# Start of a one-core decoder step: fewer filler transposes, another load order, first chunk ahead of the weight splits

## The chip, the cores and the metric

The kernel runs on one core of one Trainium2 chip. The metric is the device time of one launch in microseconds (us). Before the change it is 1370.39 us, the median of three runs (1368.74 to 1370.82).

The engines' names in the rows: PE is TensorE (PEld its weight loads), DVE is VectorE, ACT is ScalarE, POOL is GpSimd, SP is SyncE, which issues DMAs only. A q behind a name (SPq, POOLq) is the engine's instruction queue.

## The reference, cut to what matters

One inference step of a two-layer decoder trunk. A prompt group (512 tokens) and a sample group (8 sequences of 4 tokens) share all weights, so the kernel works on 544 columns, the last 32 of them the sample's. Only the first norm and the first projection matter here:

```
def ada_terms(c, w, b):
    return jnp.split(jax.nn.silu(c) @ w + b, 6, axis=-1)
def modulate(h, shift, scale):
    return h * (1.0 + scale[:, None, :]) + shift[:, None, :]
...
for layer in range(DEPTH):
    sh1, sc1, g1, sh2, sc2, g2 = ada_terms(c, w_ada[layer], b_ada[layer])
    h = modulate(rms_norm(x, norm_g[layer, 0]), sh1, sc1)
    if layer % 2 == 0:
        q, k, v, bg, cg, xin = jnp.split(h @ w_in_ab[i], splits, axis=-1)
        ...   # block-sparse attention, short convolution, output projection, residual
    else:
        ...   # gated MLP over chunks of 128
    h = modulate(rms_norm(x, norm_g[layer, 1]), sh2, sc2)
    x = x + g2[:, None, :] * (jnp.square(jax.nn.relu(h @ w_ff1[layer])) @ w_ff2[layer])
```

`w_ada` is 1024 x 6144 and `w_in_ab` 1024 x 3072 in layer 0, all float32. The whole step reads some 190 MB.

## The kernel before

**Tiling.** The activations are kept transposed: a chunk is 128 of the 1024 model channels by 544 tokens, so `x` has 8 chunks (KC = 8). A weight panel is 1024 x 256 floats (1 MB) and goes to one of two slots of `raw`. A unit is 128 output columns. For float32 accuracy each operand is split in two parts: ScalarE copies a unit's weights to a rounded high part (`split_hi`, line 623), VectorE subtracts it from the original (`split_lo`, line 996), and the normed activations are split in the same way. A unit then costs, for each chunk, six matmuls of 272 columns (`products`, line 1610): high x high, high x low, low x high, in two column halves. Everything from about 37 us to the end is such matmuls, one after another on TensorE.

**Order.** There is no scheduler: each engine's program is written out by hand, and semaphores order the engines. A semaphore wait stands in an engine's program at a place, and all that is written behind it waits too. DMAs are issued by SyncE (x, vectors, weight panels, key pages) and by GpSimd (the conditioning weights `w_ada`, value pages).

**The start**, which the change edits:

1. SyncE issues, in this order: the conditioning rows and the identity, `x` (four loads of 512 KB and one of 128 KB), the vector rows `vec_rows` (biases `b_ada`, `norm_g`, `conv_w`; 140 rows of 512 bytes, semaphore `vec_in`), the first weight panel (`load_panel`, `raw_in[0]`), and later the second. GpSimd issues sixteen loads of 512 KB of `w_ada` (`ada_first` 8, `ada_second_a` and `_b` 4 each), and further ones once TensorE has used the first.
2. TensorE turns the conditioning rows, runs 64 transposes of the identity whose result nobody reads (line 1714, "filler"), and waits for `x_in`. It then transposes x chunk by chunk (lines 1720, 1721), VectorE copies each chunk out (line 1156).
3. TensorE waits for `vec_in` and transposes the vector rows (lines 1723, 1724). Behind that wait stand the matmuls on the first `w_ada` half (`half_products(0)`, line 1695), between them the matmuls that spread the 1/rms of each token (lines 1728, 1729, from `x_diag`, line 1161), 16 fillers (line 1733), the turn of the product (`half_turn`, line 1707) and 40 fillers (line 1736).
4. VectorE forms shift and scale (`adaT` line 1172, `amod` line 1181) for chunks 0 to 3. For each chunk: `front` x * rstd on VectorE (line 1060), the modulated prompt columns on ScalarE (line 720), the 32 sample columns on GpSimd in two instructions (lines 455 and 458, `norm_apply`), the high part on ScalarE (line 724) and the low part on VectorE (`back`, line 1065, semaphore `h`).
5. TensorE does units 0 and 1 together, chunk by chunk (`pair`), once both low weight parts are there (`lo_done` 2) and chunk k is there (`h` k + 1). Ahead of chunk 3 it does `half_products(1)`, ahead of chunk 4 the second turn and two more chunks of `w_ada`.

Of the kernel before, what the change touches and what calls it, by code (L numbers as in the profile page):

```python
# [24 lines left out]
SEQ = 512  # L25
# [18 lines left out]
def trunk_kernel(nc, a, out):  # L44
# [133 lines left out]
    with ctx:  # L178
# [139 lines left out]
        def _(sp):  # L318
# [6 lines left out]
            sp.dma_start(xs_tok[:, :], a["x_sample"].rearrange("b t n -> (b t) n")).then_inc(x_in, 16)  # L325
            sp.dma_start(vec_rows[0:96, :], a["b_ada"].rearrange("l (c n) -> (l c) n", n=128)).then_inc(vec_in, 16)
            sp.dma_start(vec_rows[96:128, :], a["norm_g"].rearrange("l s (c n) -> (l s c) n", n=128)).then_inc(vec_in, 16)
            sp.dma_start(vec_rows2[:, :], a["conv_w"].rearrange("l w (c n) -> (l w c) n", n=128)).then_inc(vec_in, 16)

            def load_panel(p, slot, src, wait=True):  # L330
# [3 lines left out]
                sp.dma_start(raw[:, slot, :, :], src).then_inc(raw_in[slot], 16)  # L334

            def two_panels(p, view, col, rows=None):
                for s in range(2):
                    src = view[:, :, ds(col + 256 * s, 256)] if rows is None else view[:, ds(rows, KC), ds(col + 256 * s, 256)]
                    load_panel(p + s, s, src)

            load_panel(0, 0, panel["in_ab"][:, :, 0:256], wait=False)
            sp.wait_ge(ada0_in[5], 32)
# [80 lines left out]
        def _(pool):  # L423
# [20 lines left out]
            def norm_apply(nn, chunks=range(KC)):  # L444
# [3 lines left out]
                for c in chunks:  # L448
                    if nn == 0 and c == 4:
                        pool.wait_ge(s["mod"], 2)  # L450
                    pool.wait_ge(s["u"], c + 1)
# [23 lines left out]
            load_first(1)  # L475
            norm_apply(0, range(4))
            pool.wait_ge(ada_used, 8)
            for k in (2, 3):
                load_first(k)
            norm_apply(0, (4, 5))  # L480
            for k in (4, 5):
# [132 lines left out]
        def _(act):  # L614
# [97 lines left out]
            def apply_chunk(nn, c):  # L712
                s = norm[nn]
                sh = SHIFT[nn]
                if nn == 0 and c == 4:
                    act.wait_ge(s["mod"], 2)
                act.wait_ge(s["u"], c + 1)
# [28 lines left out]
            act.wait_ge(half_pe, 1)  # L746
            A(ada_sb[:, 0:256], AP[:, 0:256], ACT.Copy).then_inc(half_cp, 1)
            split_hi((0, 0))
            split_hi((0, 1))
            for c in range(4):  # L750
                apply_chunk(0, c)
# [237 lines left out]
        def _(dve):  # L989
# [164 lines left out]
            for c in range(KC):  # L1154
                dve.wait_ge(pe_x, c + 1)
                V.tensor_copy(x[:, c, :], G[c % 2][:, 0:NTOK]).then_inc(x_cp, 1)
                if c == 4:
                    dve.wait_ge(c_in, 48)
                    dve.wait_ge(x_sq, 7)
                    for tt in range(5):  # L1160
                        V.tensor_scalar(x_diag[:, tt, :], ident[:, :], x_ss[:, 2, tt:tt + 1], None, ALU.mult).then_inc(x_dg, 1)
# [23 lines left out]

            half_turn(0)
            dve.wait_ge(norm[0]["rs"], 2)
            front(0, 0)
            front(0, 1)
            split_lo((0, 0))  # L1190
            back(0, 0)
            split_lo((0, 1))
# [3 lines left out]
            front(0, 5)  # L1196
            half_turn(1)
            for c in range(4, KC):
                if 5 < c + 1 < KC:
# [398 lines left out]
        def _(pe):  # L1598
# [113 lines left out]
            pe.wait_ge(dve_c, 3)  # L1712
            for _ in range(64):
                tr(ST[:, 1, 128:256], ident[:, :], ident[:, :])  # L1714
# [16 lines left out]
            pe.wait_ge(x_cp, KC)  # L1731
            for _ in range(16):
                tr(G[1][:, 896:1024], ident[:, :], ident[:, :])
            half_turn(0)
            for _ in range(40):
                tr(G[1][:, 896:1024], ident[:, :], ident[:, :])
# [431 lines left out]
```

## Time and profile before

| | |
|---|---|
| median of three runs | 1370.39 us |
| the profiled execution, its own time | 1368.23 us |
| its span (first to last instruction) | 1366.6 us |
| TensorE busy | 1340.5 us, 98% of the span |
| VectorE, ScalarE, GpSimd busy | 659.5, 465.1, 192.5 us |
| share of the chain that ended last on TensorE | 93% |
| first matmul of a unit starts | 37.03 us after the span's start |

The span and the profiled execution's own time differ by 1.6 us. Times in the rows count from the span's start. A busy TensorE is not TensorE at its peak: the fillers count as busy as well. The chain of waits goes back from the last instruction, at each step to what released it; time ahead of 37 us is on it as much as time behind it.

### The profile page before, as it was taken

What the parts mean: (1) busy time and instruction counts of PE and PEld (TensorE: products, weight loads), DVE (VectorE), ACT (ScalarE), POOL (GpSimd) and SP (SyncE); (2) the same over time, 40 slices, a digit from 0 to 9 for tenths busy, and PEclk for the clock granted to TensorE, in tenths of its full rate; (3) what the DMA queues carried; (4) which work ended last, traced back from release to release, by engine and by line L of the source; (5) the groups of instructions that cost most, each with busy time, mean ns of one, the idle gap of its engine ahead of it and who ended that gap; (6) DMA issues with size and microseconds to landing.
All of it is one profiled execution on the core that took longest, in us unless ns stands there. A gap on an engine that the chain in (4) does not pass through costs nothing.

```text
span 1366.6 us, 26620 instructions
## 1 busy us (share of the span) xinstructions
PE 1340.5 (98%) x10622; PEld 1247.9 (91%) x10622; DVE 659.5 (48%) x1203; ACT 465.1 (34%) x776; POOL 192.5 (14%) x270
## 2 busy tenths in 40 slices
PE   8899999999999999999999999999999999999997
PEld 6789877678888988998999999999999999999997
DVE  3444332665645633333334653667565343443465
ACT  3433322445333423123224331323344231321354
POOL 4200163951400100001000210003001000000000
PEclk9999999999999999999999999999999999999999
DMA  9977796213664456345322221223224222223142
GB/s 341 375 253 248 227 308 226 95 63 126 215 216 154 154 188 213 93 157 188 130 63 91 94 93 63 66 64 95 90 69 132 68 88 91 92 92 93 64 152 97
DMA packets 128813, 195.70 MB, mean 143 GB/s; under 512 B 5884, under 2 KB 104713, under 8 KB 125652
## 3 DMA queue, kind: packets, MB, share of 16 engines
q1 hardware_dynamic: 112004, 122.83, 28.0%
q0 software_dynamic: 16720, 71.64, 14.9%
q8 instruction: 61, 1.00, 0.3%
q14 instruction: 28, 0.23, 0.0%
HBM read 189.82 MB, written 4.62 MB: 142 GB/s over the span
## 4 chain that ended last, share of the span: by engine, by line
PE 93%; DVE 2%; ACT 1%; DMA 1%; issue 1%; POOL 0%; POOLq 0%; DVEq 0%; SPq 0%; ACTq 0%
PE gemm L1610 77%; PE gemm L2004 3%; PE aux_ps L1645 2%; PE gemm L1765 2%; PE stat_ps L1777 1%; PE aux_ps L1813 1%; PE gemm L1919 1%; PE stat_ps L1714 1%; PE stat_ps L1962 1%; ACT P L832 1%; DMA v_third<-in_cache_v 1%; PE aux_ps L1695 1%; DMA ada_w<-in_w_ada 1%; PE aux_ps L1753 0%; PE aux_ps L1919 0%
## 5 line engine op out<-in xcount | busy, mean ns | idle before, releaser
L1610 PE MATMUL gemm<-h_split,w_hi 128*128 128x272 f32 (+1 forms) x3328 | 568.7, 293 | 4.7 <-DVE h_split L1065 1.9
L1610 PEld LDWEIGHTS gemm<-h_split,w_hi 128*128 128x128 f32 x3328 | 469.8, 189 | 44.5 <-issue 38.6
L1610 PE MATMUL gemm<-h_split,w_lo 128*128 128x272 f32 (+1 forms) x1664 | 346.2, 289 | 0.0
L1610 PE MATMUL gemm<-hid_split,w_hi 128*128 128x272 f32 x2048 | 340.9, 288 | 0.0
L623 ACT ACTIVATE w_hi<-raw_panels 128x1024 fp32r<-128x1024 f32 x192 | 201.9, 1053 | 303.5 <-PE gemm L1610 300.7
L1610 PEld LDWEIGHTS gemm<-hid_split,w_hi 128*128 128x128 f32 x2048 | 289.5, 188 | 0.0
L996 DVE TENSOR_TENSOR w_lo<-raw_panels,w_hi 128x1024 fp32r<-128x1024 f32 x192 | 236.1, 1231 | 100.2 <-ACT w_hi L623 98.9
L1610 PEld LDWEIGHTS gemm<-h_split,w_lo 128*128 128x128 f32 x1664 | 262.7, 188 | 0.0
L1610 PE MATMUL gemm<-hid_split,w_lo 128*128 128x272 f32 x1024 | 211.6, 288 | 0.0
L1610 PEld LDWEIGHTS gemm<-hid_split,w_lo 128*128 128x128 f32 x1024 | 160.5, 188 | 0.0
L1010 DVE SCALAR_TENSOR_TENSOR ffv<-gemm,rel 128x544 f32<-128x544 f32 x48 | 34.8, 724 | 174.4 <-ACT rel L643 174.4
L1026 DVE TENSOR_TENSOR rtmp<-gemm,adaT 128x32 f32<-128x32 f32 x72 | 13.7, 191 | 190.0 <-PE gemm L1610 190.0
L643 ACT ACTIVATE rel<-gemm 128x544 f32<-128x544 f32 x48 | 30.0, 625 | 204.3 <-PE gemm L1610 204.3
L442 POOL TENSOR_TENSOR ssq<-ssq,sq 128x544 f32<-128x544 f32 x18 | 38.1, 2116 | 225.3 <-ACT sq L662 225.0
L1029 DVE SCALAR_TENSOR_TENSOR x_resid<-gemm,adaT,x_resid 128x512 f32<-128x512 f32 (+1 forms) x72 | 53.7, 746 | 0.0
L2004 PE MATMUL gemm<-hid_split,w_hi 128*128 128x256 f32 (+1 forms) x256 | 50.1, 293 | 0.1
L636 ACT ACTIVATE ab<-gemm 128x544 f32<-128x544 f32 x24 | 15.0, 624 | 81.5 <-PE gemm L1610 81.5
L433 POOL DMA_DIRECT2D ada_w<-in_w_ada x24 | 12.8, 534 | 207.8 <-PE aux_ps L1645 206.7
L1014 DVE TENSOR_TENSOR hid_split<-ffv,hid_split 128x544 f32 (+1 forms) x48 | 34.8, 725 | 11.5 <-ACT hid_split L645 11.0
L2004 PEld LDWEIGHTS gemm<-hid_split,w_hi 128*128 128x128 f32 x256 | 39.9, 189 | 0.4 <-DVE hid_split L1014 0.3
L1238 DVE COPY kT_pages<-gemm 128x512 f32<-128x512 f32 x32 | 22.1, 691 | 36.3 <-PE gemm L1765 35.8
L1765 PE MATMUL gemm<-ident,kv_ring 128*128 128x128 f32 x256 | 37.4, 274 | 0.0
(311 smaller groups left out, 1256.8 us busy)
## 6 DMA issues: line engine op xcount, KB each, us to landing
raw_panels<-in_w_ff SPq DMA_DIRECT2D x68, 1024.0 KB, 5.4
ada_w<-in_w_ada POOLq DMA_DIRECT2D x36, 1024.0 KB, 5.4
kv_ring<-in_cache_k SPq DMA_DIRECT2D x64, 256.0 KB, 3.6
raw_panels<-in_w_in_ab SPq DMA_DIRECT2D x12, 1024.0 KB, 8.7
kv_ring<-in_cache_v POOLq DMA_DIRECT2D x36, 256.0 KB, 4.4
raw_panels<-in_w_in_c SPq DMA_DIRECT2D x8, 1024.0 KB, 5.7
v_third<-in_cache_v POOLq DMA_DIRECT2D x28, 256.0 KB, 4.6
ada_first<-in_w_ada POOLq DMA_DIRECT2D x8, 512.0 KB, 11.6
```

Source lines behind the costliest of these rows:

```text
L442: nc.gpsimd.tensor_tensor(ssq[:, :], ssq[:, :], sq[:, m % 2, :], ALU.add).then_inc(s["acc"], 1)
L623: A(w_hi[:, s, :, :], raw[:, (s // 2) % 2, :, 128 * (s % 2):128 * (s % 2) + 128], ACT.Copy).then_inc(hi_done, 1)
L643: A(rel[:, s % 2, :], gall[s % 2], ACT.Relu).then_inc(relu_r, 1)
L996: V.tensor_tensor(w_lo[:, s, :, :], raw[:, (s // 2) % 2, :, 128 * (s % 2):128 * (s % 2) + 128], w_hi[:, s, :, :].bitcast(f32), ALU.subtrac ...
L1010: V.scalar_tensor_tensor(ffv[:, :], gall[s % 2], 0.0, rel[:, s % 2, :], ALU.max, ALU.mult).then_inc(psum_free, 1)
L1014: V.tensor_tensor(hid[:, ds(m, 1), 1, :], ffv[:, :].unsqueeze(1), hid[:, ds(m, 1), 0, :].bitcast(f32), ALU.subtract).then_inc(hid_rdy, 1)
L1029: V.scalar_tensor_tensor(xp, gp[s % 2], adaT[:, ds(gate + m, 1), 0:1].rearrange("p a r -> p (a r)"), xp, ALU.mult, ALU.add).then_inc(res_t ...
L1238: V.tensor_copy(kT[:, :, b, 128 * pg:128 * pg + 128], KTB[1].rearrange("p (r n) -> p r n", r=4)).then_inc(kt_dve, 1)
L1610: ins = mm(G[slot][:, 512 - T0W * (1 - half):512 + (T0W + rows) * half], w[:, s, k, :], rhs(k, part, T0W * half, T0W + rows * half), start ...
L1645: ins = mm(AP[32 * j:32 * j + 32, :], cT[:, k, :], ada_w[:, k % 2, 512 * j:512 * j + 512], start=(k == 0), stop=(k == KC - 1))
L1765: ins = tr(KTB[n % 2][:, 128 * pr:128 * pr + 128], kv_ring[:, pos % 8, 128 * pr:128 * pr + 128], ident[:, :])
L2004: ins = mm(last_rows(t % 2, ps), w[:, t % 4, k, :], hid[:, k, part, cols], start=(k == 0 and w is w_hi and part == 0), stop=(k == KC - 1 a ...
```

## The change

Five edits, all in the first 60 us of the program:

- SyncE issues the first weight panel ahead of the three loads of vector rows.
- TensorE runs 44 fillers instead of 64 ahead of x, 4 instead of 16 ahead of the first turn, and 32 instead of 40 behind it.
- VectorE makes the five `x_diag` tiles after the seventh copy of x (c == 6) instead of the fifth, and the first two `front` ahead of `half_turn(0)`.
- ScalarE modulates and splits chunk 0 ahead of the first two weight splits.
- The sample columns of chunks 0 and 4 go from GpSimd to VectorE (new function `sample_part`). GpSimd's program for this norm becomes chunks 1 to 3, 5, 6 and 7.

```
--- before.py
+++ after.py
@@ sync
+            def load_panel(p, slot, src, wait=True):
+
+                if wait:
+                    sp.wait_ge(lo_done, 2 * p - 2)
+                sp.dma_start(raw[:, slot, :, :], src).then_inc(raw_in[slot], 16)
+
+            load_panel(0, 0, panel["in_ab"][:, :, 0:256], wait=False)
             sp.dma_start(vec_rows[0:96, :], a["b_ada"].rearrange("l (c n) -> (l c) n", n=128)).then_inc(vec_in, 16)
             sp.dma_start(vec_rows[96:128, :], a["norm_g"].rearrange("l s (c n) -> (l s c) n", n=128)).then_inc(vec_in, 16)
             sp.dma_start(vec_rows2[:, :], a["conv_w"].rearrange("l w (c n) -> (l w c) n", n=128)).then_inc(vec_in, 16)
...
-            load_panel(0, 0, panel["in_ab"][:, :, 0:256], wait=False)
             sp.wait_ge(ada0_in[5], 32)
@@ gpsimd, norm_apply
-                    if nn == 0 and c == 4:
-                        pool.wait_ge(s["mod"], 2)
+                    if nn == 0 and c in (1, 5):
+                        pool.wait_ge(s["sm"], 2 * c)
...
-            norm_apply(0, range(4))
+            norm_apply(0, (1, 2, 3))
...
-            norm_apply(0, (4, 5))
+            norm_apply(0, (5,))
@@ scalar
-                if nn == 0 and c == 4:
-                    act.wait_ge(s["mod"], 2)
+                if nn == 0 and c % 4 == 0:
+                    act.wait_ge(s["mod"], 1 + c // 4)
...
+            apply_chunk(0, 0)
             split_hi((0, 0))
             split_hi((0, 1))
-            for c in range(4):
+            for c in range(1, 4):
                 apply_chunk(0, c)
@@ vector
-                if c == 4:
+                if c == 6:
...
-            half_turn(0)
+            def sample_part(c):
+
+                st = norm[0]
+                dve.wait_ge(st["u"], c + 1)
+                if c:
+                    dve.wait_ge(st["sm"], 2 * c)
+                    dve.wait_ge(st["hi"], c - 1)
+                    dve.wait_ge(st["h"], c - 1)
+                V.tensor_tensor(bt(hf[:, c % 2, SEQ:]), bt(uu[:, c % 2, SEQ:]), per_row(amod[:, c, 1:9]),
+                                ALU.mult).then_inc(st["sm"], 1)
+                dve.wait_ge(st["sm"], 2 * c + 1)
+                V.tensor_tensor(bt(hf[:, c % 2, SEQ:]), bt(hf[:, c % 2, SEQ:]), per_row(adaT[:, c, 1:9]),
+                                ALU.add).then_inc(st["sm"], 1)
+
             dve.wait_ge(norm[0]["rs"], 2)
             front(0, 0)
             front(0, 1)
+            half_turn(0)
+            sample_part(0)
+            back(0, 0)
             split_lo((0, 0))
-            back(0, 0)
             split_lo((0, 1))
...
             half_turn(1)
+            sample_part(4)
@@ tensor
-            for _ in range(64):
+            for _ in range(44):
                 tr(ST[:, 1, 128:256], ident[:, :], ident[:, :])
...
-            for _ in range(16):
+            for _ in range(4):
                 tr(G[1][:, 896:1024], ident[:, :], ident[:, :])
             half_turn(0)
-            for _ in range(40):
+            for _ in range(32):
```

What the program issues, in order. SyncE at its start, before:

```order
L324 DMA x_tok<-in_x_prompt 128x1024 x4
L325 DMA xs_tok<-in_x_sample 32x1024
L326 DMA vec_rows<-in_b_ada 96x128
L327 DMA vec_rows<-in_norm_g 32x128
L328 DMA vec_rows_102<-in_conv_w 12x128
L334 DMA raw_panels<-in_w_in_ab 128x8x256 x2
```

And after (`raw_panels` is `raw`; 128x8x256 floats are one panel of 1 MB):

```order
L324 DMA x_tok<-in_x_prompt 128x1024 x4
L325 DMA xs_tok<-in_x_sample 32x1024
L330 DMA raw_panels<-in_w_in_ab 128x8x256
L333 DMA vec_rows<-in_b_ada 96x128
L334 DMA vec_rows<-in_norm_g 32x128
L335 DMA vec_rows_102<-in_conv_w 12x128
L330 DMA raw_panels<-in_w_in_ab 128x8x256
```

The panel has moved past the three loads of vector rows; nothing else moves on SyncE.

ScalarE around the first weight splits, before (`hf` is the modulated chunk, `h_split` its high part, `w_hi` the high part of the weights):

```order
L747 ACTIVATE ada_sb<-aux_ps 128x256 [waits half_pe]
L623 ACTIVATE w_hi<-raw_panels 128x1024 [waits raw_in0] x2
L720 ACTIVATE hf<-uu,adaT,amod 128x512 [waits norm0_u]
L724 ACTIVATE h_split<-hf 128x544 [waits norm0_sm,norm0_hf]
L720 ACTIVATE hf<-uu,adaT,amod 128x512 [waits norm0_u]
L724 ACTIVATE h_split<-hf 128x544 [waits norm0_sm,norm0_hf]
```

And after:

```order
L747 ACTIVATE ada_sb<-aux_ps 128x256 [waits half_pe]
L720 ACTIVATE hf<-uu,adaT,amod 128x512 [waits norm0_u,norm0_mod]
L724 ACTIVATE h_split<-hf 128x544 [waits norm0_sm,norm0_hf]
L623 ACTIVATE w_hi<-raw_panels 128x1024 [waits raw_in0] x2
L720 ACTIVATE hf<-uu,adaT,amod 128x512 [waits norm0_u]
L724 ACTIVATE h_split<-hf 128x544 [waits norm0_sm,norm0_hf]
```

The two weight splits now stand behind chunk 0, and chunk 0 waits for the scale (`norm0_mod`).

VectorE from the copied vector rows to the second weight split, before:

```order
L1163 COPY vec<-aux_ps 128x140 [waits pe_rows]
L1172 TENSOR_TENSOR adaT<-aux_ps,vec 128x2x9 [waits half_pe,dve_c]
L1172 TENSOR_TENSOR adaT<-aux_ps,vec 128x2x9 x3
L1181 SCALAR_TENSOR_TENSOR amod<-adaT,vec 128x36 [waits half_T]
L1060 TENSOR_TENSOR uu<-x_resid,rstd 128x544 [waits norm0_rs,norm0_mod]
L1060 TENSOR_TENSOR uu<-x_resid,rstd 128x544
L996 TENSOR_TENSOR w_lo<-raw_panels,w_hi 128x1024 [waits hi_done]
L1065 TENSOR_TENSOR h_split<-hf,h_split 128x544 [waits norm0_hi]
L996 TENSOR_TENSOR w_lo<-raw_panels,w_hi 128x1024 [waits hi_done]
```

And after:

```order
L1164 COPY vec<-aux_ps 128x140 [waits pe_rows]
L1061 TENSOR_TENSOR uu<-x_resid,rstd 128x544 [waits norm0_rs,dve_c]
L1061 TENSOR_TENSOR uu<-x_resid,rstd 128x544
L1173 TENSOR_TENSOR adaT<-aux_ps,vec 128x2x9 [waits half_pe]
L1173 TENSOR_TENSOR adaT<-aux_ps,vec 128x2x9 x3
L1182 SCALAR_TENSOR_TENSOR amod<-adaT,vec 128x36 [waits half_T]
L1195 TENSOR_TENSOR hf<-uu,amod 128x32 [waits norm0_u,norm0_mod]
L1198 TENSOR_TENSOR hf<-hf,adaT 128x32 [waits norm0_sm]
L1066 TENSOR_TENSOR h_split<-hf,h_split 128x544 [waits norm0_hi]
L997 TENSOR_TENSOR w_lo<-raw_panels,w_hi 128x1024 [waits hi_done] x2
```

The two `front` are ahead of the scale, the two small instructions on 32 columns are new, and both weight subtractions stand behind chunk 0's low part.

## Rows read from the trace of the kernel before

**Rows 1.** The page: the span, and each engine's busy time, share and instructions.

```profile
span 1366.6 us, 26620 instructions
...
PE 1340.5 (98%) x10622; PEld 1247.9 (91%) x10622; DVE 659.5 (48%) x1203; ACT 465.1 (34%) x776; POOL 192.5 (14%) x270
```

**Rows 2.** Chain of waits: start us, us, what.

```profile
6.57 9.48 PE stat_ps L1714 x64
...
23.21 0.26 PE aux_ps L1723
...
28.78 1.90 PE gemm L1733 x16
...
31.46 0.21 DVE amod L1181
...
33.23 1.12 POOL hf L458
...
40.60 1.77 PE gemm L1610 x12
```

**Rows 3.** Timeline of PE: start, us, line, tiles, count [idle before <-releaser].

```profile
15.89 0.60 PE L1720 MATMUL gemm<-ident,x_tok 128*128 128x128 f32 x4
...
22.97 0.24 PE L1721 MATMUL gemm<-ident,xs_tok 32*128 32x32 f32 x1
...
30.51 0.38 PE L1707 MATMUL aux_ps<-ident,ada_sb 128*128 128x128 f32 x2
30.73 4.53 PE L1736 MATMUL gemm<-ident 128*128 128x128 f32 x40
37.03 0.77 PE L1610 MATMUL gemm<-h_split,w_hi 128*128 128x272 f32 x4 [1.77 <-DVE w_lo L996]
```

**Rows 4.** Timeline of ACT, the same columns.

```profile
12.40 1.06 ACT L738 ACTIVATE x_junk<-x_tok 128x1024 f32<-128x1024 f32 x1 [7.37 <-DMA xs_tok<-in_x_sample]
...
28.85 0.38 ACT L747 ACTIVATE ada_sb<-aux_ps 128x256 f32<-128x256 f32 x1 [1.21 <-PE aux_ps L1695]
29.13 2.00 ACT L623 ACTIVATE w_hi<-raw_panels 128x1024 fp32r<-128x1024 f32 x2
32.45 0.82 ACT L720 ACTIVATE hf<-uu,adaT,amod 128x512 f32<-128x512 f32 x1 [1.32 <-DVE uu L1060]
34.43 0.66 ACT L724 ACTIVATE h_split<-hf 128x544 fp32r<-128x544 f32 x1 [1.16 <-POOL hf L458]
```

**Rows 5.** VectorE at the second weight subtraction, timeline.

```profile
35.76 1.22 DVE L996 TENSOR_TENSOR w_lo<-raw_panels,w_hi 128x1024 fp32r<-128x1024 f32 x1
```

**Rows 6.** DMA queues from 11 to 13 us: packets, MB, share of 16 engines.

```profile
q1 hardware_dynamic: 165, 0.07, 15.5%
```

**Rows 7.** DMA queues from 13 to 25 us.

```profile
q1 hardware_dynamic: 968, 0.97, 25.0%
```

**Rows 8.** DMA queues from 25 to 28.2 us.

```profile
q1 hardware_dynamic: 79, 0.07, 6.5%
```

**Rows 9.** Issues from 3.8 to 9.5 us: KB each, us to landing.

```profile
raw_panels<-in_w_in_ab SPq DMA_DIRECT2D x1, 1024.0 KB, 22.3
```

**Rows 10.** SyncE's queue, timeline.

```profile
5.83 26.12 SPq L334 DMA_DIRECT2D raw_panels<-in_w_in_ab  x2
```

**Rows 11.** Fillers from 6.57 to 7.5 us: ns min/median/max.

```profile
L1714 PE MATMUL stat_ps<-ident x5: 421/421/448, 6.6 to 7.4; 128*128 128x128 f32 x5
```

**Rows 12.** Fillers from 12 to 13 us.

```profile
L1714 PE MATMUL stat_ps<-ident x12: 272/272/273, 11.7 to 12.9; 128*128 128x128 f32 x12
```

**Rows 13.** Stretches near the end: PE, PEld, DVE, ACT, POOL, PEclk, DMA, GB/s.

```profile
1358.00:1360.00 2.00, 0.55 (x3) 0.27 (x3) 1.24 (x5) 1.27 (x8) 0.00 (x0) 1.00 0.00 0
...
1363.00:1366.00 3.00, 0.00 (x0) 0.00 (x0) 0.00 (x0) 0.00 (x0) 0.00 (x0) 0.50 0.89 329
```

**Rows 14.** The tile `ada_first`: ns min/median/max, first and last start; landing.

```profile
L465 POOL DMA_DIRECT2D ada_first<-in_w_ada x8: 722/722/875, 3.9 to 9.1; - x8
...
DMA to landing us min/median/max: 8.2/11.6/16.4
```

More of the change, by code:

```diff
@@ L325, in _ @@
             sp.dma_start(xs_tok[:, :], a["x_sample"].rearrange("b t n -> (b t) n")).then_inc(x_in, 16)
-            sp.dma_start(vec_rows[0:96, :], a["b_ada"].rearrange("l (c n) -> (l c) n", n=128)).then_inc(vec_in, 16)
-            sp.dma_start(vec_rows[96:128, :], a["norm_g"].rearrange("l s (c n) -> (l s c) n", n=128)).then_inc(vec_in, 16)
-            sp.dma_start(vec_rows2[:, :], a["conv_w"].rearrange("l w (c n) -> (l w c) n", n=128)).then_inc(vec_in, 16)
             def load_panel(p, slot, src, wait=True):
@@ L334, in load_panel @@
                 sp.dma_start(raw[:, slot, :, :], src).then_inc(raw_in[slot], 16)
+            load_panel(0, 0, panel["in_ab"][:, :, 0:256], wait=False)
+            sp.dma_start(vec_rows[0:96, :], a["b_ada"].rearrange("l (c n) -> (l c) n", n=128)).then_inc(vec_in, 16)
+            sp.dma_start(vec_rows[96:128, :], a["norm_g"].rearrange("l s (c n) -> (l s c) n", n=128)).then_inc(vec_in, 16)
+            sp.dma_start(vec_rows2[:, :], a["conv_w"].rearrange("l w (c n) -> (l w c) n", n=128)).then_inc(vec_in, 16)
             def two_panels(p, view, col, rows=None):
```

## The prediction, made before the changed kernel was run

> **What bounds the kernel now.** I read the page first: TensorE is busy for 1340.5 of 1366.6 us [rows 1], so behind the first unit nothing but TensorE's own matmuls counts, and a shift of the first unit's start is a shift of the end. Then the chain of waits over the first 60 us, for what sets that start. The reader is to see five links: fillers to 16.05 us (64 in 9.48 us), x's transposes and copies, the vector rows at 23.21, the conditioning product, its last half ending at 28.78, 16 fillers, the scale `amod` done at 31.67, and a GpSimd step of 1.12 us in chunk 0 [rows 2]. Third, the timeline of TensorE: x's transposes start at 15.89 behind the fillers, the first unit at 37.03, released by `w_lo` [rows 3], whose second subtraction ran at 35.76 [rows 5]. ScalarE's timeline says x had been there since 12.40, and that the two weight splits ran at 29.13 [rows 4]. Last, the DMA queues in stretches, for when the vector rows and the panel came; that decides this case.
>
> **Part 1, the panel ahead of the vector rows.** TensorE waits for the vector rows ahead of line 1723, and the whole conditioning product stands behind that wait. In before it was free: from 11 to 13 us SyncE's queue (q1) moved 165 packets but only 0.07 MB [rows 6], which is the 140 rows of 512 bytes (0.072 MB) and some markers. They were issued just ahead of the panel, which was issued at 5.83 [rows 10]; the panel's 1 KB packets came only behind them: 968 from 13 to 25 us, 79 to 28.2 [rows 7, 8], and it landed 22.3 us after its issue, at 28.1 [rows 9]. So this queue moved its loads in the order of issue, and the other queue held it to some 81 packets per us. After the change the same packets go through the same queue with the panel first. The panel lands some 1.9 us earlier (140 rows and their markers, 165 packets at 81 per us are 2.0), about 26.2, and the vector rows land where the panel did, at 28.1. Bounds: 25.0 us, if the rows' share of the last 79 packets is not the late one, and 28.4. I take 28.1, since the vector rows stand last on each ring. TensorE will have finished x's transposes near 20.5 (part 2), so it stands idle for 7.6 us, and line 1723 starts at 28.1 instead of 23.1. **+5.0 us** (bounds +1.9 to +5.3).
>
> The Trainium skill (DMA: Bandwidth & Descriptors, Queues, rings and completion order) says that descriptors of one ring are consumed in ring order, but that completion is not in order of issue over the sixteen engines. Only its second half would speak for the change; a wait for all three vector loads needs every ring, and by its first half the sum stays +5.0.
>
> **Part 2, fillers ahead of x.** 20 fewer. At their end they take (4.53 - 0.27)/39 = 0.11 us each [rows 3, 12], so x's transposes start 2.2 us earlier, at 13.7, still behind x's arrival at 12.4 [rows 4]. They end 2.2 us earlier or, with `x_diag` moved from the fifth to the seventh copy, about 2.6: near 20.5 instead of 23.2 [rows 3]. All of that is cover for the wait of part 1: worth **0**. If the vectors came early it would be worth 2.3, up to where the last of `ada_first` lands: issued at 9.1, 16.4 us to landing, 25.5 [rows 14].
>
> **Part 3, what 7.6 idle us do to TensorE's clock.** The first fillers took 421 ns, later ones 272 [rows 11, 12]: half rate (1.2 GHz) first, then 2.4 GHz. With 0.21 us apart at half rate and 0.11 at full, 64 in 9.48 us means 22 slow ones, so the rise came about 4.7 us after the fillers began. At the program's end the last matmuls lie between 1358 and 1360, and the granted clock is 0.50 from 1363 [rows 13]: it fell within 3 to 5 us of idling. An idle stretch of 7.6 us is longer, so I expect half rate again from about 28 to 33 us. In 4.7 us at half rate 2.35 us of work are lost; the conditioning product behind the wait is 5.6 us of such work (23.21 to 28.78 [rows 2]), so none of the loss is hidden. **+2.35 us**, taking the rise as long as it took at the start; bounds 0, if the clock stays up, and +5.6, if it rises only behind the whole product.
>
> The Trainium skill (TensorE: Matmul & The Clock Gate, Part 1) calls the half rate the default state, which activity releases. By that the sum is the one with +2.35; without it the total is the warm rival's below.
>
> **Part 4, 12 fewer fillers ahead of the turn.** The product's end to the turn was 30.51 - 28.78 = 1.73 us [rows 2, 3]. Now ScalarE's copy of the product (it starts 0.07 after the product's end and takes 0.38 [rows 2, 4]) and the 4 fillers in 0.45 run side by side, and I take 0.49. **-1.24 us** (bounds -1.3 to -1.0). The 8 fewer fillers behind the turn end in idle time in both kernels (1.77 us idle ahead of the first unit [rows 3]): 0. The idle left there is some 2.5 us, shorter than the stretch after which the clock fell.
>
> **Part 5, from the scale to the first unit.** Before: 31.67 to 37.03 = 5.36 us [rows 2, 3]. After, in a row: chunk 0 modulated 0.82, its high part 0.66 [rows 4], two weight splits 2.00 [rows 4], the second subtraction 1.22 [rows 5] (the first is hidden beside the second split, but for some 0.2), and hand-overs: 4.95. The edit takes the GpSimd step of 1.12 and a `front` out of the chain, but puts the two splits, which were done ahead of the scale, into it. **-0.4 us** (bounds -0.8 to +0.3). The sample columns on VectorE run beside ScalarE's 0.82 us: 0. If that cover goes, they cost about 0.4 us. For chunk 4 the same, beside ScalarE again: 0, bounds -0.3 to +0.3.
>
> **Part 6, later.** Chunks 1 to 3: chunk 2 now follows `front` 2, which waits behind the second subtraction as before; its matmuls came 3.6 us after the first unit's start (40.60 [rows 2]), and the same steps in a row give 3.6 again: 0, bounds -0.5 to +0.5. The loads that follow (second panel, further `w_ada`, key pages) are released by steps that shift along, and TensorE waited for no load behind 37 us: 0, bounds 0 to +0.5.
>
> **Sum.** 5.0 + 2.35 - 1.24 - 0.4 = **+5.7 us**. Against the profiled execution's own time, 1368.2 (span 1366.6 and 1.6 around it), that is 1373.9. That execution lies 2.2 below the median of the three runs, 1370.39, and in the terms of that median it is **1376.1**.
>
> **Rivals.**
> *The wait without the cold clock.* TensorE idles but the clock stays up or is back at once. For it: the fall is seen once only, at the program's end; against it: the half rate at both ends of the program [rows 11, 13]. 5.0 - 1.24 - 0.4 = +3.4: 1373.8.
> *The vector rows come early* (the other side, faster). They overtake the panel, or the panel's packets leave room, and `vec_in` is complete before TensorE asks at 20.5. For it: they are small, 0.07 MB. Against it: the panel waited for them in the same queue [rows 6 to 8]. Then the conditioning product waits for the last of `ada_first` at 25.5 [rows 14] and ends near 26.5 instead of 28.78 (-2.3), and with -1.24 and -0.4 it is -3.9, 1366.5. The point from which it decides is 24.8 us: rows that land later than that (1.6 us, parts 4 and 5, behind 23.15) make the first unit later than before.
> *The rows come at about 24 us*, the late packets being the panel's own ring's. TensorE idles 3.5 us, too short for the clock to fall; the start moves by +0.9 - 1.24 - 0.4 = -0.7: 1369.7, no change.
> *The clock rises late.* The same wait, with 4 us lost where the bound is 5.6, and +0.5 from part 6: 5.0 + 4.0 - 1.24 - 0.4 + 0.5 = +7.9: 1378.3. For it: at the start 22 fillers in a row were needed; against it: nothing that shows a longer rise than 4.7 us.
>
> **How the numbers follow.** The main case has 0.65, the late rise 0.05, the warm clock 0.12, the early rows 0.10, rows at 24 us 0.08. 0.2% is 2.7 us, about what a measurement of this kernel tells from no change. Faster 0.10 is the early rows. Same 0.12: the rows at 24 us, and a third of the warm case, whose +3.4 lies near the bound. Slower 0.78. The range for 8 in 10 goes from the warm clock's 1373.8, less 1.3 for the spread of the runs (1368.74 to 1370.82), to the late rise: 1372.5 to 1378.3.
>
> **What would show it.** In the changed kernel's profile: line 1723 starts at about 28.1, with TensorE idle from about 20.5 until `vec_rows` is there; a granted clock of 0.50 somewhere between 24 and 33 us, and the product behind line 1723 in about 8 us instead of 5.6; `ada_first`'s last product near 36; the turn 0.5 us behind it; the first unit near 42.7; the two `w_hi` behind chunk 0, at about 39; the end later by the same 5 to 6 us. The panel lands near 26.2, earlier than before. It is wrong if line 1723 starts before 24 us; then look at the first unit, near 33. If line 1723 starts near 28 but the first unit near 40.4, the clock part is wrong; if the first unit is at 42.7 and the end is not later, a wait behind 60 us that I don't see had room.

## The result, and the profile after

| | before | after |
|---|---|---|
| median of six runs | 1369.98 us (1366.71 to 1370.82) | 1376.82 us (1374.52 to 1376.97) |
| ratio, 95% interval | 1 | 1.0048 [1.0037, 1.0059] |
| the profiled execution, its own time | 1368.23 us | 1376.76 us |
| its span | 1366.6 us | 1375.1 us |
| first matmul of a unit | 37.03 us | 42.69 us |
| chunk 2 of the first units | 40.60 us | 47.33 us |

The change made the kernel slower: by 6.8 us by the medians, by 8.5 us between the two profiled executions. Forecast were 1376.1 us and a range of 1372.5 to 1378.3.

The page of after, with TensorE's busy time and its number of matmuls:

```profile
span 1375.1 us, 26542 instructions
...
PE 1341.3 (98%) x10582; PEld 1247.4 (91%) x10582; DVE 659.1 (48%) x1207; ACT 464.7 (34%) x776; POOL 190.5 (14%) x266
```

TensorE was busy 0.8 us longer than in before [rows 1] in a span 8.5 us longer, although it ran 40 fillers fewer, which at 0.11 us each are 4.4 us. So the loss is not idle time alone: a part of it is busy time at half rate, as the clock shows below. The chain of waits over the first 62 us (start us, us, what) says where:

```profile
5.15 3.50 SPq L333
...
9.33 19.29 DMA vec_rows<-in_conv_w
...
28.66 0.47 PE aux_ps L1740
...
36.12 0.58 PE gemm L1750 x4
...
37.56 0.21 DVE amod L1182
37.79 0.82 ACT hf L720
...
39.20 1.05 ACT w_hi L623
...
42.69 6.30 PE gemm L1627 x36
```

The link of 19.29 us is the last load of vector rows, where before had TensorE's own fillers [rows 2]. Line 1740 is the line 1723 of before. Behind it stand the product to 36.12, the turn (36.62 in the timeline below), the scale, chunk 0's modulation and the weight splits, as forecast. The timeline of TensorE (start, us, line, tiles, count, idle before and its releaser) has the same places, to be held against [rows 3]:

```profile
20.34 0.24 PE L1738 MATMUL gemm<-ident,xs_tok 32*128 32x32 f32 x1
28.66 0.47 PE L1740 MATMUL aux_ps<-ident,vec_rows 128*128 128x128 f32 x1 [8.08 <-DMA vec_rows<-in_conv_w]
...
36.62 0.44 PE L1724 MATMUL aux_ps<-ident,ada_sb 128*128 128x128 f32 x2
...
42.69 1.15 PE L1627 MATMUL gemm<-h_split,w_hi 128*128 128x272 f32 x4 [2.14 <-DVE w_lo L997]
...
47.33 0.66 PE L1627 MATMUL gemm<-h_split,w_hi 128*128 128x272 f32 x4
```

TensorE is idle for 8.08 us, the largest gap that the change makes. In this stretch the DMA queues (packets, MB, share of 16 engines) show the order turned round; first 13 to 25 us, then 25 to 28.2:

```profile
q1 hardware_dynamic: 972, 0.94, 23.8%
...
q1 hardware_dynamic: 114, 0.04, 5.1%
```

In before the last 79 packets of that queue carried 0.07 MB [rows 8], the panel's; now 114 carry 0.04 MB, the 512-byte rows among them. The queue as a whole gives away nothing (972 packets against 968 [rows 7]). The panel, issued at 4.66, landed 21.9 us later, at 26.6; the last of the rows was there at 28.6.

The clock, in stretches of after (us, PE, PEld, DVE, ACT, POOL, PEclk, DMA, GB/s):

```profile
22.00:24.00 2.00, 0.00 (x0) 0.00 (x0) 0.20 (x1) 0.00 (x0) 0.00 (x0) 0.59 1.04 376
...
28.00:32.00 4.00, 3.34 (x30) 1.71 (x34) 0.30 (x1) 0.00 (x0) 0.00 (x0) 0.50 1.04 390
32.00:34.00 2.00, 2.00 (x22) 1.16 (x14) 0.00 (x0) 0.00 (x0) 0.00 (x0) 0.85 1.01 381
...
43.00:46.00 3.00, 3.00 (x15) 3.00 (x15) 2.12 (x4) 2.03 (x3) 1.73 (x4) 0.50 1.05 404
```

The last matmul ended at 20.58. A mean of 0.59 from 22 to 24 is 0.36 us at full rate (2.4 GHz) and the rest at half (1.2 GHz), so the clock fell near 22.4. It was at half rate from 28 to 32 and rose near 32.6 (0.85 is 0.6 us at half). That was forecast. The fourth row was not: the clock is at half rate again from 43 to 46 (it fell at 42.85, just behind the first unit's start, and was back at 46.27), behind an idle stretch of only 2.14 us. Chunks 0 and 1 took 4.6 us (42.69 to 47.33) instead of before's 3.6, in which there was a wait for chunk 2 besides.

**Where the rest of the 8.5 us lies.** At chunk 2 after is 6.7 us behind before, at 196 us 5.9 (before had waited 0.87 us for a load of values at 187.67, after 0.15 us at 193.58). Then two things that this one execution has and before's has not. The first is half rate for 3.4 us from 271.55, behind a wait of 0.84 us for the attention weights at 270.56, which brings it to 7.4. Before has the same wait at the same place, and its clock stayed up:

```profile
264.64 0.70 PE L1919 MATMUL gemm<-ab 64*128 64x256 f32 x2 [0.84 <-ACT PT_odd L860]
```

The second is a wait for conditioning weights:

```profile
372.68 1.06 PE L1662 MATMUL aux_ps<-ada_w,cT 128*32 128x512 f32 x8 [0.96 <-DMA ada_w<-in_w_ada]
```

With what TensorE lost around it, 1.1 us, that makes 8.5, and it stays so to the end. Such losses differ in place and size from one profiled execution to the next (e8's are below), and the times of one kernel differ by 2 to 8 us from run to run. The spread goes with the clock: of the 23 runs of before beside the first experiments, the twelve with a mean granted clock of 0.998 or more took 1368.5 us in the mean, the eight with 0.996 or less 1371.1. The profiled execution of before had 0.999 and no half rate until 1363 us; it lies 1.75 us below its kernel's median, while that of after lies at its own. That is why 8.5 stands here against 6.8 by the medians. So terms are read at the start here and times from medians.

### The profile page after: what moved, and what is told of

Same layout as the page of the kernel before. It is cut to its first block, busy times and chain, and to the rows that moved or that the text cites. A ratio compares the mean times of both kernels' runs of the same rounds, so it can differ in the third digit from the quotient of the medians.

```text
span 1375.1 us, 26542 instructions
## 1 busy us (share of the span) xinstructions
PE 1341.3 (98%) x10582; PEld 1247.4 (91%) x10582; DVE 659.1 (48%) x1207; ACT 464.7 (34%) x776; POOL 190.5 (14%) x266
## 4 chain that ended last, share of the span: by engine, by line
PE 91%; DMA 3%; issue 2%; DVE 1%; ACT 1%; SPq 1%; POOL 0%; POOLq 0%; DVEq 0%; ACTq 0%
PE gemm L1627 76%; PE gemm L2021 3%; PE gemm L1782 2%; PE aux_ps L1662 2%; DMA vec_rows<-in_conv_w 1%; DMA ada_w<-in_w_ada 1%; PE stat_ps L1794 1%; PE aux_ps L1830 1%; PE gemm L1936 1%; PE stat_ps L1979 1%; ACT P L833 1%; PE aux_ps L1712 1%; DMA v_third<-in_cache_v 1%; PE aux_ps L1770 0%; PE aux_ps L1936 0%
## 5 line engine op out<-in xcount | busy, mean ns | idle before, releaser
L1027 DVE TENSOR_TENSOR rtmp<-gemm,adaT 128x32 f32<-128x32 f32 x72 | 13.7, 191 | 189.1 <-PE gemm L1627 189.1
```

## The experiments

Two theories were held against each other. **The wait**: the time is that of the vector rows behind the panel, and the cold clock that follows from it. **The rest of the edit**: the fewer fillers, the order on ScalarE and the sample columns on VectorE cost or bring something of their own. The first four kernels ran on one chip (before beside them: 1369.4, 23 runs), the next three on another (before 1369.27, 27 runs), the last on a third (before 1369.0, 17 runs). After itself was not run on these chips, so a time is best held against the before beside it: after is 6.8 us above its own.

### The order of the loads undone: e1_vec_first

After, with SyncE's loads in the old order:

```
+            (the three loads of vec_rows)
             load_panel(0, 0, panel["in_ab"][:, :, 0:256], wait=False)
-            (the three loads of vec_rows)
```

> The changed kernel with the three loads of vector rows again ahead of the first panel on SyncE; all else as changed. Theory (the wait for the vector rows and the cold clock behind it are the whole loss): the vector rows are turned near 20.7 us instead of 28.66, the product waits for the last of ada_first at about 25.5 and ends near 26.6, the first unit starts 6.6 us behind that as in the changed kernel (36.12 to 42.69), at 33.2, against 42.69 changed and 37.03 before. Chunk 2's matmuls at about 36.8 (before 40.60). Time about 1366 (before 1370, changed 1376.8). Rival (the fewer fillers or the later weight splits cost by themselves): the first unit starts behind 36 and the time is 1370 or more. Rival 2 (the clock falls in the short gap ahead of ada_first's last tile): first unit near 35, time about 1368.

Measured: 1370.13 (1367.69 to 1374.14, 12 runs), ratio 1.0006 [0.9995, 1.0016]. The first units started where the rival "the vector rows come early" had put them (near 33). TensorE's timeline:

```profile
19.21 0.33 PE L1740 MATMUL aux_ps<-ident,vec_rows 128*128 128x128 f32 x1
...
25.59 1.07 PE L1712 MATMUL aux_ps<-ada_first,cT 128*32 128x256 f32 x16 [1.60 <-DMA ada_first<-in_w_ada]
...
33.23 1.08 PE L1627 MATMUL gemm<-h_split,w_hi 128*128 128x272 f32 x4 [2.14 <-DVE w_lo L997]
...
77.44 0.71 PE L1782 MATMUL gemm<-ident,kv_ring 128*128 128x128 f32 x4 [4.00 <-ACT kT_pages L775]
```

The one edit takes 9.5 us off the first unit (42.69 to 33.23) and 6.7 off the median, or 6.1 if each kernel is held against the before beside it (0.7 above it instead of 6.8): the loss was this order, and the other edits together do not lose time. But the time was expected 4 us lower. The head start on before, 3.8 us at the first unit, is gone at 77 us, where TensorE stands idle for 4.00 us; behind that wait it is 1.7 us behind before. (This execution took 1373.43 us, 3.3 above its kernel's median, so the size of this loss in the mean is not known. It has half rate three times, from 33.5, 77.9 and 269.0.) The releaser named is ScalarE's copy; ScalarE itself had waited. Its timeline:

```profile
74.81 2.00 ACT L623 ACTIVATE w_hi<-raw_panels 128x1024 fp32r<-128x1024 f32 x2 [4.35 <-DMA raw_panels<-in_w_in_ab]
```

In before the same splits ran at 72.86 without a wait. Stretches of before suggest why nothing was won there:

```profile
36.00:60.00 24.00, 21.02 (x194) 16.95 (x195) 14.33 (x23) 14.09 (x20) 7.29 (x16) 1.00 1.04 375
...
70.00:75.00 5.00, 5.00 (x44) 3.41 (x42) 1.06 (x1) 2.66 (x4) 0.00 (x0) 1.00 1.04 403
```

The DMA engines are full (share 1.04, 375 and 403 GB/s) up to 75 us, so what is loaded by then can hardly come earlier, whatever TensorE gained. A later start was paid in full; an earlier one ran into the loads here. That the loads take the whole gain is an argument from this trace; e6 to e8 try it.

### The order of the loads alone: e2_panel_first_only

Before, with the panel ahead of the vector rows and nothing else.

> The kernel before with only the first panel's load moved ahead of the vector rows; fillers 64, 16, 40 as before. Theory: x's transposes end at 23.1, the vector rows land at 28.6 as in the changed kernel, TensorE idles 5.5 us, its clock falls again, the product takes 7 to 7.5 us instead of 5.6. First unit at 37.03 + 5.5 + about 1.8 = 44.3 us; time 1370 + 7 = 1377, about as the changed kernel: then the other edits together are worth about nothing in the changed kernel. Rival (the clock stays up in a gap of 5.5 us): first unit at 42.5, time 1375.5. Rival (the loss in the changed kernel comes from the other edits): 1370.

Measured: 1376.9 (1376.33 to 1378.81, 4 runs), ratio 1.0053 [1.0034, 1.0071]. TensorE's timeline, with the lines of before:

```profile
28.17 0.47 PE L1723 MATMUL aux_ps<-ident,vec_rows 128*128 128x128 f32 x1 [4.69 <-DMA vec_rows<-in_conv_w]
...
44.05 0.77 PE L1610 MATMUL gemm<-h_split,w_hi 128*128 128x272 f32 x4 [1.77 <-DVE w_lo L996]
...
47.62 0.77 PE L1610 MATMUL gemm<-h_split,w_hi 128*128 128x272 f32 x4 [0.29 <-DVE h_split L1065]
```

One edit alone makes the whole loss: 7.0 us at the first unit and at chunk 2, 7.5 in the time (1376.9 against the 1369.4 beside it). Its parts are 5.0 for the wait (28.17 against 23.14) and 2.0 for the clock, whose stretches are

```profile
24.00:26.00 2.00, 0.00 (x0) 0.00 (x0) 0.25 (x1) 0.00 (x0) 0.00 (x0) 0.93 1.04 370
26.00:30.00 4.00, 1.83 (x14) 0.95 (x18) 0.30 (x1) 0.00 (x0) 0.00 (x0) 0.50 1.03 385
```

Here TensorE idled from 23.5, and the fall came near 25.7. A gap of 4.7 us was as bad for the clock as one of 8.1. The product then took 35.80 - 28.17 = 7.6 us, against 5.6 in before. The wait for chunk 2 of before (0.29 us) is there, and no half rate at the first unit, with 40 fillers behind the turn and 1.77 us of idling.

### The wait kept, the clock kept up: e3_filled_gap

```
             (the last of x's transposes)
+            for _ in range(74):
+                tr(ST[:, 1, 128:256], ident[:, :], ident[:, :])
             pe.wait_ge(vec_in, 48)
```

> The changed kernel with 74 more fillers between x's last transpose and the wait for the vector rows (74 x 0.11 = 8.1 us, the gap of 8.1). Theory (part of the loss is the cold clock): granted clock 1.00 throughout from about 12 us, the product behind line 1740's turn takes 5.6 us instead of 7.46 (28.66 to 36.12), first unit at 42.69 - 1.8 = 40.9; if the second fall of the clock (42.85 to 46.27 in the changed kernel) goes as well, chunk 2's matmuls start 2.9 us earlier, at 44.4 instead of 47.33. Time 1376.8 - 2.9 = 1373.9, or 1375 if only the first part goes. Rival (the product is not bound by TensorE's clock): product 7.4 us again, time 1376.8.

Measured: 1374.77 (1372.23 to 1379.35, 9 runs), ratio 1.0036 [1.0022, 1.005].

```profile
19.87 8.30 PE L1740 MATMUL stat_ps<-ident 128*128 128x128 f32 x74
28.62 0.33 PE L1742 MATMUL aux_ps<-ident,vec_rows 128*128 128x128 f32 x1 [0.45 <-DMA vec_rows<-in_conv_w]
...
32.33 1.93 PE L1712 MATMUL aux_ps<-ada_first,cT 128*32 128x256 f32 x32
...
40.83 0.77 PE L1627 MATMUL gemm<-h_split,w_hi 128*128 128x272 f32 x4 [2.14 <-DVE w_lo L997]
...
44.40 0.77 PE L1627 MATMUL gemm<-h_split,w_hi 128*128 128x272 f32 x4 [0.29 <-DVE h_split L1066]
```

and the clock:

```profile
28.60:34.00 5.40, 5.38 (x76) 3.41 (x76) 1.08 (x3) 0.69 (x2) 0.00 (x0) 1.00 1.04 390
34.00:46.00 12.00, 9.58 (x82) 8.72 (x74) 8.98 (x18) 7.95 (x11) 3.65 (x8) 1.00 1.05 373
```

The rows come at 28.6 whatever TensorE does; with the clock up, the product takes 5.64 us (28.62 to 34.26) instead of 7.46, and the first unit starts 1.86 us earlier than in after. That is the price of the first fall, measured by itself. The second row holds a surprise: behind the same 32 fillers and the same idle 2.14 us the clock did not fall here, and chunk 2 came at 44.40, 2.9 us earlier than in after. So the idle 2.14 us alone do not decide; what came before them counts too. The medians differ by 2.05 us (1374.77 and 1376.82), by 1.5 if each is held against the before beside it, with this kernel's runs spread over 7 us; the intervals of the two ratios overlap. So the gain is measured at the start, and in the time only roughly.

### More fillers behind the turn: e4_48_behind

After with `range(48)` in place of `range(32)` at line 1752.

> The changed kernel with 48 instead of 32 fillers behind the first turn (the 16 more take 1.8 us of the 2.14 us idle ahead of the first unit). Theory (the fewer fillers let the clock fall for 3.4 us just as the first unit starts, and this costs 1.1 us because chunks 0 and 1 then take 4.6 us instead of 3.3): granted clock stays 1.00 from 32.6 us on, first unit at 42.69 unchanged, chunk 2's matmuls at 46.3 instead of 47.33, time 1376.8 - 1.1 = 1375.7. Rival (the fall comes from the long idle stretch before, whatever stands here): clock 0.50 near 43 again, chunk 2 at 47.3, time 1376.8.

Measured: 1376.03 (1374.78 to 1377.33, 5 runs), ratio 1.0048 [1.0033, 1.0063].

```profile
42.21 0.78 PE L1627 MATMUL gemm<-h_split,w_hi 128*128 128x272 f32 x4 [0.39 <-DVE w_lo L997]
...
45.78 0.76 PE L1627 MATMUL gemm<-h_split,w_hi 128*128 128x272 f32 x4 [0.30 <-DVE h_split L1066]
```

```profile
42.00:46.00 4.00, 3.49 (x25) 3.27 (x26) 3.12 (x6) 2.58 (x5) 1.73 (x4) 1.00 1.03 395
```

With the gap filled, the clock stays up and chunk 2 comes 3.57 us behind the first unit instead of 4.64. That the second fall costs 1.1 us at the start is shown. That the fillers prevent it rests on several kernels: e3 had no fall behind the same 2.14 us either, but in all four kernels with 48 fillers (e4, e6, e7, e8: a gap of 0.39 or 0.40 us) there was none, while after and e1 fell. That it reaches the time is not: the ratio is that of after, with an interval of 0.0015 to either side.

### The turn of the vector rows behind the product: e5_turn_behind_product

After (panel first), but TensorE asks for the rows only behind the whole conditioning product, which doesn't need them:

```
-            pe.wait_ge(vec_in, 48)
-            tr(TP[:, 0:128], vec_rows[:, :], ident[:, :])
-            tr(TP[:, 128:140], vec_rows2[:, :], ident[0:12, 0:12]).then_inc(pe_rows, 1)
             half_products(0, ...)
+            (the same three lines)
             for _ in range(4):
```

> The changed kernel (panel first) with TensorE's wait for the vector rows and their two transposes moved behind the whole conditioning product. Theory (it is the place of the wait, ahead of the product, that costs): the product runs from about 20.3, waits for the last of ada_first at 25.8, ends near 26.8; the vector rows still land at 28.6; VectorE copies them (0.3) and then does two fronts (1.36) ahead of the scale, so amod is done at about 31.3 and the first unit starts 4.9 later, at 36.2 (changed 42.69, before 37.03). Time 1376.8 - 6.5 - 1.1 = 1369.2, about the kernel before. Rival (the late rows cost the same wherever they are waited for): first unit behind 40, time 1375.

Measured: 1369.34 (1367.35 to 1371.54, 10 runs), ratio 0.9997 [0.9988, 1.0007].

```profile
28.51 0.33 PE L1746 MATMUL aux_ps<-ident,vec_rows 128*128 128x128 f32 x1 [1.70 <-DMA vec_rows<-in_conv_w]
...
36.23 0.77 PE L1627 MATMUL gemm<-h_split,w_hi 128*128 128x272 f32 x4 [1.27 <-DVE w_lo L997]
```

The rows come as late as in after (28.51), the loads stand as in after, and the loss is gone: the time is 0.1 us above the before beside it, where after is 6.8 above its own. So it was not the late rows as such, but that 5.6 us of other work stood behind TensorE's wait for them, and that nothing kept the clock up meanwhile. (The clock fell here too, from 29.0 to 32.4, behind this gap of 1.70 us, but only the turn and fillers ran at half rate.)

### Early rows and more fillers: e6_vec_first_48

e1 with 48 fillers behind the turn, to take the half rate out of e1's first chunks.

> Vector rows ahead of the panel again, and 48 instead of 32 fillers behind the first turn. With the vector rows first and 32 fillers the first unit started at 33.23, 3.8 us ahead of the kernel before, and the time was 1370.1 against 1369.4: TensorE then stood idle for 4.0 us near 74 us, where ScalarE's weight split waited for a panel, and its clock fell at 33.5 and 77.9. Theory (the loads, which run without a pause until 77 us, bind there, so that a start ahead of before's is lost): first unit 33.2, chunk 2 at 36.8 (no fall at 33.5), ScalarE's split again waits for its panel until 74.8, TensorE idle ahead of it 4 to 5.5 us, time 1370 as without the fillers. Rival (the fall of the clock at 33.5 and what follows from it ate the gain): time 1367 to 1368, idle near 74 no longer than 3 us.

Measured: 1368.68 (1366.69 to 1371.69, 11 runs), ratio 0.9995 [0.9986, 1.0005].

```profile
32.90 0.77 PE L1627 MATMUL gemm<-h_split,w_hi 128*128 128x272 f32 x4 [0.40 <-DVE w_lo L997]
36.47 0.77 PE L1627 MATMUL gemm<-h_split,w_hi 128*128 128x272 f32 x4 [0.29 <-DVE h_split L1066]
```

Chunk 2 is 4.1 us ahead of before. The wait that I expected near 74 did not come; ScalarE waited for panels earlier instead:

```profile
44.92 1.06 ACT L623 ACTIVATE w_hi<-raw_panels 128x1024 fp32r<-128x1024 f32 x1 [2.65 <-DMA raw_panels<-in_w_in_ab]
...
60.62 1.06 ACT L623 ACTIVATE w_hi<-raw_panels 128x1024 fp32r<-128x1024 f32 x1 [4.74 <-DMA raw_panels<-in_w_in_ab]
```

Chunk 4's high part stands behind the first of these splits in ScalarE's program, and through it TensorE waited 2.58 us at 48.19, with half rate from 48.1 to 51.5. The third panel even came later than in before: issued at 43.09 us here and at 43.15 there, it took 17.5 us to land against 7.2; why was not tried. The place of the wait moved, and most of the gain did not reach the end. The time lies between what the theory (1370) and the rival (1367 to 1368) said, so this run does not decide between them.

### Less to load ahead of the panels: e7_constants_late

e6 with six tables of constants (0.58 MB), which the attention needs later, issued behind the fourth panel.

> As the kernel with vector rows first and 48 fillers, and six constants that attention and later steps need (dist and head_mask 256 KB each, tri 64 KB, three small ones; 0.58 MB) issued behind panel 4 instead of ahead of panel 2. Theory (the loads bind near 75 us): 0.58 MB at 380 GB/s are 1.5 us, the panel that ScalarE waits for at 74.8 lands about 1.5 us earlier, TensorE's idle stretch there is 1.5 us shorter, time 1368.5, 1.5 below the kernel with 48 fillers. Rival (the order within SyncE's queue does not matter, or GpSimd's loads take the room): no change, 1370.

Measured: 1368.38 (1366.32 to 1369.44, 11 runs), ratio 0.999 [0.9981, 0.9999]. The third panel landed at 52.7 instead of 60.6 and its split did not wait; the second panel's split did as before, and with it TensorE, 2.71 us at 48.58:

```profile
45.32 1.06 ACT L625 ACTIVATE w_hi<-raw_panels 128x1024 fp32r<-128x1024 f32 x1 [2.77 <-DMA raw_panels<-in_w_in_ab]
```

The second panel, which holds up the start, came no earlier (landed at 45.3 against 44.9). The expected time of 1368.5 was met, but by luck: the wait near 75 us that was to shrink was not there in e6 either, and the 0.3 us between the two medians tell nothing.

### The second panel's split out of the way: e8_second_panel_split_later

e7 with ScalarE's split of unit 2 moved behind chunk 5, so that chunks 4 and 5 no longer wait for that panel:

```
-            split_hi((0, 2))
...
+                if c == 5:
+                    split_hi((0, 2))
```

> As the kernel with vector rows first, 48 fillers and late constants, and on ScalarE the weight split of the second panel (unit 2) behind chunk 5 instead of ahead of chunk 4. There the split waited 2.8 us for the panel, which landed at 45.3, TensorE stood idle 2.7 us and its clock fell from 48.74 to 52.15. Theory: chunk 4's matmuls start near 47.2 instead of 48.58, TensorE's idle ahead of them is about 1.3 us as in the kernel before, no fall of the clock there; unit 2 is not delayed; time 1368.4 - 1.4 - about 0.5 = 1366.5, if nothing later takes it back. Rival (later loads, v_third and ada_w, for which TensorE waited 2.6 us in all, take the head start back): 1368.

Measured: 1367.13 (1364.47 to 1372.56, 12 runs), ratio 0.9991 [0.9979, 1.0003].

```profile
47.46 0.77 PE L1630 MATMUL gemm<-h_split,w_hi 128*128 128x272 f32 x4 [1.19 <-DVE h_split L1069]
```

Chunk 4 is 1.1 us earlier (48.58 in e7), as expected; the time lies between theory (1366.5) and rival (1368). In the profiled execution this kernel is 3.4 us ahead of before at 55 us, 2.4 at 194, 2.0 at 245, 0.5 at 282 and 0.6 behind at 366. TensorE's waits between 60 and 380 us (total, times, longest) show what stands there:

```profile
PE gemm L1939 <- ACT PT_odd L864: 3.0, 3, 1.1
...
PE aux_ps L1665 <- DMA ada_w<-in_w_ada: 1.0, 2, 0.5
PE aux_ps L1833 <- DMA v_third<-in_cache_v: 0.8, 2, 0.5
PE aux_ps L1833 <- DMA kv_ring<-in_cache_v: 0.6, 1, 0.6
```

2.4 us of load waits, against 1.1 us in before between the same times, and a spell of half rate from 263.0 to 266.4, in which 1.5 us were lost. Before's profiled execution has no such spell, though most other runs of before have a lower mean clock (0.995 to 0.999), so these two traces make the variant look worse than the medians do (1367.13 against 1369.0). How much of the head start these take in the mean over executions is open: one profile per kernel doesn't tell it. The best of the variants are about 0.1% below before. e7's interval is just clear of 1, the only one below it among eight kernels, so even that gain is not sure.

## Why the prediction was right

| Step | forecast us | measured us |
|---|---|---|
| 1, vector rows behind the panel | +5.0 | +5.5 |
| 3, half rate on the product | +2.35 | +1.8 |
| 4, 12 fewer fillers ahead of the turn | -1.24 | -1.2 |
| 5, scale to first unit | -0.4 | -0.4 |
| first unit | +5.7 | +5.66 |
| 6, first unit to chunk 2 | 0 | +1.07 |
| the time | +5.7 | +6.8 |

**Part 1** holds. SyncE's queue moved its loads in the order of issue: the panel landed at 26.6 (forecast 26.2), the rows at 28.6 (28.1). e1 and e2 show the same from both sides, with 19.21 and 28.17 for the same instruction. The wait came out 0.2 us beyond its bound of 5.3 (28.66 against 23.14, where the row of the two transposes starts in before). The issue of the first of the three loads took 3.50 us, but it does not explain the 0.4 us by itself: in e2 it took 3.45, and the rows were turned at 28.17, as forecast.

**Part 2** holds: the transposes of x began at 14.11 (forecast 13.7: the 44 fillers took 7.70 us, so by the prediction's own working some 27 of them ran at half rate, not 22) and ended at 20.58 (20.5), and the 20 fillers less were worth nothing behind a wait to 28.66. In e1, where the rows are early, they were worth what was said: the product waits for `ada_first` at 25.59 (25.5), and the first unit is at 33.23 ("near 33").

**Part 3** holds in its mechanism, shown by e3 (product 5.64 us with the clock up, 7.46 without). The size was 0.5 too high, most of it because the clock rose 3.9 us after TensorE began again (4.4 in e2), not 4.7.

**Parts 4 and 5** hold to 0.05 us: product's end to turn 0.50, scale to first unit 42.69 - 37.77 = 4.92. The sample columns ran on VectorE at 37.79 and 38.01, beside ScalarE's 0.82 us.

**Part 6 failed.** It read from [rows 13] that the clock falls within 3 to 5 us of idling, and took 2.5 idle us ahead of the first unit as too short. After shows a fall 1.8 us after the last matmul, e2 one 2.2 us and e4 one 1.4 us after it, and the half rate came also behind the 2.14 us ahead of the first unit. The rival with the rows at 24 us leaned on the same reading when it called 3.5 idle us too short for a fall. The eight fillers less behind the turn, costed at nothing, made that gap 0.4 us longer than in before (2.14 against 1.77 [rows 3]); with 16 more (e4) there was no fall. e3 has the gap of 2.14 us and no fall, so [rows 13] was not only a coarse reading; a gap's length alone was the wrong question. The load half of part 6 was right for a late start: in after TensorE waited for no load between the first unit and 193 us.

**The time.** 6.7 us at chunk 2, 6.8 by the medians: the shift of the start passed to the end whole, as the first paragraph of the prediction argued. The interval of the ratio allows 5.1 to 8.1 us.

**Where it was luck.** The first unit came within 0.1 us of the forecast because part 1 was 0.5 too low and part 3 0.5 too high. The median came within 0.7 us of 1376.1 although the change cost 1.1 us more than was said: the forecast started from 1370.39, the median of three runs of before, which with three more became 1369.98.

**A rival that would have failed if its condition had come true.** "The vector rows come early" gave 1366.5. e1 is that case: the start was as it said, the time 1370.1. Its working took the shift of the start as a shift of the end in both directions, and so left out what meets an early start: in e1 and e6 TensorE waited for panels, directly or through ScalarE, while the DMA engines were full to 75 us. That they were full was to be seen in the trace of before, and with it the chance of "faster" should have been nearer to none.

Of the whole change, one line, the load order, cost 6 to 7 us of time (6.7 between the medians of after and e1, 6.1 against the before beside each; 7.5 for e2, the same line alone); the other four edits together are within the measurement of nothing (e1, 1.0006 [0.9995, 1.0016]), although they start the first unit 3.8 us earlier.

## What to carry to other kernels

- A small load that gates a queue of work on another engine goes ahead of a large one in the same DMA queue; if it cannot, move the wait for it behind the work that doesn't need it (e5: the same late rows, and the 6.8 us are gone).
- Count what stands behind a wait twice: once as a delay, and once again at half rate if TensorE idles there. At the first unit, 2.14 idle us were followed by half rate in two kernels of three (after, e1; not e3), so fillers that "end in idle time" are not free to remove.
- Before an earlier start is booked as a gain, look at the DMA share up to the point where the loads are done: here a late start was paid in full (6.8 us for 6.7 at chunk 2), and an early one met the loads (e6: 4.1 us at chunk 2, 0.6 in the time, which is within the noise).

## What the runs showed of the hardware that was not expected

- TensorE's granted clock fell 1.8 us (after), 2.2 us (e2) and 1.4 us (e4) after its last matmul, and came back 3.9 us (after) and 4.4 us (e2) after work began again. It also fell behind short gaps of 0.8 to 2.7 us, once or twice in the profiled execution of every kernel but before: behind 2.14 us in after and e1, 1.70 in e5, 2.58 in e6, 2.71 in e7, and behind 0.84 or 0.85 us in the attention in after, e1, e3 and e8. One such place, behind the gap of 0.84 us at 270.56:

```profile
272.00:274.00 2.00, 2.00 (x10) 2.00 (x10) 1.97 (x6) 0.00 (x0) 1.90 (x4) 0.50 1.06 369
```

  Before at the same place of the program, with nearly twice the matmuls in the same time:

```profile
266.00:268.00 2.00, 2.00 (x19) 2.00 (x18) 2.00 (x5) 0.00 (x0) 1.90 (x4) 1.00 0.99 351
```

  What decides between falling and not falling behind such a gap was not settled: e3 and after have the same one of 2.14 us, before and after the same one of 0.84 us.
- An issue on SyncE's queue can itself take long, and the order decides: behind the panel the first of the three vector loads took 3.2 to 3.6 us in all five kernels with the panel first (3.50 in after, line 333, the two behind it 0.59 and 0.74), and 0.4 to 0.6 us in all five where it stands ahead of the panel. What holds the issue was not tried.
